# One ring of five row slots for each expert table, in place of a shared ring of ten

## The chip, the core and the metric

The kernel runs on one core of a Trainium2 chip. The metric is the device time of one execution in microseconds (us). The core has five engines that run side by side and meet at semaphores: TensorE (PE, matrix products), VectorE (DVE), ScalarE (ACT), GpSimd (POOL) and SyncE (SP). POOL and SP issue transfers to the core's 16 DMA engines.

## The reference

A two-layer encoder step for 512 prompt positions and 32 sample positions. Each layer adds a mixer (three causal token mixers between two projections) and then a PEER block: for each token, 8 heads pick 16 experts each by product keys, and each picked expert contributes `gelu(x . u) * gate * v`, with one row of 1024 floats from each of two tables in memory.

```python
def peer(h, w_q, sub_keys, expert_u, expert_v):
    q = (t @ w_q).reshape(T, PEER_HEADS, 2, PEER_DHALF)
    s = jnp.einsum('thpd,hpnd->thpn', q, sub_keys)
    ts, ti = lax.top_k(s, PEER_TOPK)
    ...
    best_s, best_j = lax.top_k(cand_s, PEER_TOPK)
    ids = jnp.take_along_axis(cand_i, best_j, axis=-1)
    gates = jax.nn.softmax(best_s, axis=-1)
    ...
        act = jax.nn.gelu(jnp.einsum('td,thkd->thk', xb, expert_u[idb]), approximate=False)
        return jnp.einsum('thk,thkd->td', gtb * act, expert_v[idb])
for l in range(DEPTH):
    xp = xp + mixer(rms_norm(xp, g_mix[l]), ...)
    xp = xp + peer(rms_norm(xp, g_ffn[l]), ...)
    (the same for xs)
```

## The kernel before

The tokens are cut into items: for each layer four prompt tiles of 128 tokens and the 32 sample tokens, ten items in the order of `ORDER` (L27), numbered 0 to 9. Items 4 and 7 are the sample ones; their tokens are laid out four times over the partitions, so each has 32 picks to fetch for u instead of 128.

The main loop runs over n = 0 to 10 and, in each n, over 32 ticks. I call one n a pass. Pass n does the following, spread over its ticks:

- the mixer, the queries and the routing of item n+1 (`mixer`, on all engines; its steps sit at fixed ticks, L21 to L23). On VectorE half of a tick's u rows come before the mixer's part and half behind;
- the u rows of item n: one fetch brings for each of 128 tokens (partitions) the expert_u row of one pick, 128 x 1024 floats, 512 KB. VectorE multiplies it by the token's h in PSUM and sums it up to one dot product per token (`take_row`, L1132, instruction L1137). An item of 128 picks has four in each tick, a sample item one;
- the v rows of an earlier item, by `V_PLAN` (L29): one fetch brings for one token the expert_v rows of its 128 picks, one per partition, 512 KB again. TensorE adds them up with the token's coefficients as weights into the accumulator `acc` (`add_tokens`, L800, matmul L813, two halves of 512 columns, two instructions each). Pass 1 adds item 0, and so on; items 3 and 6 are spread over two passes. In the last pass, 10, there are no u rows and no mixer, and TensorE takes the v rows in pairs: the first halves of both, then the second halves of both.

All fetches are issued by POOL in one list, `FETCHES` (L111): tick by tick, with the u and v fetches of a tick merged evenly (`merged`, L107). Pass 0 has u fetches alone; passes 1, 2, 3, 6 and 9 have four u and four v in most ticks, in turn, and some ticks with five v; passes 4 and 7 have one u and three v or so; passes 5 and 8 have four u and three or four v at first, then only u for three ticks, then two v per tick, then only u; pass 10 has v alone.

Slots: `rows` (L174) holds ten such blocks, `RING = 10` (L14). Fetch number `at` of the list goes to slot `at % RING` (L494), and POOL waits on `s_free` of that slot, the count of rows done there (L507), so it may be ten fetches ahead of the consumers, counted in the order of the list. VectorE or TensorE raises that count with its last instruction on the row (L1138, L817). `landed` (L115) is the consumer's wait for the transfer. At the start, the parameters and keys pass through slots 0 to 3.

Between passes, TensorE turns h of the next item into PSUM (`turn_h`, L782), once the last u row of the item before is done; then ScalarE applies the GELU, VectorE the gates (`weigh`), and TensorE turns the coefficients, which the v rows need.

Of the kernel before, what the change touches and what calls it, by code (L numbers as in the profile page):

```python
# [10 lines left out]
I32 = mybir.dt.int32  # L11

P = 128
RING = 10  # L14
GROUP = 8
TICKS = 32
EPS = 1e-6
# [25 lines left out]
def build(nc, A, O):  # L43
    DEPTH, D = A["g_mix"].shape
    SEQ, LS = A["x_prompt"].shape[1], A["x_sample"].shape[1]
# [63 lines left out]
        return [key for _, _, key in sorted(both)]  # L109

    FETCHES = [key for n in range(ITEMS + 1) for tick in range(TICKS) for key in merged(u_at(n, tick), v_at(n, tick))]  # L111
    AT = {key: i for i, key in enumerate(FETCHES)}
    assert len(AT) == sum(picks(v) + width(v) for v in range(ITEMS))

    def landed(engine, key):  # L115
        engine.wait_ge(s_row[AT[key] % RING], 16 * (AT[key] // RING + 1))

    def done(engine, key):
        engine.wait_ge(s_free[AT[key] % RING], AT[key] // RING + 1)

    def last_u(n):
        return "u", n, picks(n) - 1
# [37 lines left out]
    with ExitStack() as ctx:  # L160
        def sb(name, shape, dt=F32):
            return ctx.enter_context(nc.sbuf_tensor(name, shape, dt))
# [4 lines left out]
        def sem(name):  # L167
            return ctx.enter_context(nc.semaphore(name))
# [2 lines left out]
        w_out = sb("w_out_sb", [P, DC8, D])  # L171
        w_q = sb("w_q_sb", [P, DC8, D])
        keys = sb("keys", [P, HEADS, NK])
        rows = sb("rows", [P, RING, D])  # L174
        xb = sb("x_mix", [P, D])
        x_out = sb("x_out", [P, D])
        hT = sb("hT", [P, DC8, P])
# [139 lines left out]
        s_idf = sem("expert_numbers_made")  # L317
        s_iT = sem("expert_numbers_turned")
        s_idsT = sem("turned_ids_ready")
        s_row = [sem(f"row_landed_{j}") for j in range(RING)]  # L320
        s_free = [sem(f"row_done_{j}") for j in range(RING)]
        s_gelu = sem("gelu_done")
        s_coef = sem("coefficients_made")
        s_cturn = sem("coefficients_turned")
# [160 lines left out]
        @block.gpsimd  # L485
        def _(pool):
            nc.gpsimd.memset(w_pool[:, :, :, :], 0.0).then_inc(s_wpz, 1)
            nc.gpsimd.memset(ident[:, :], 0.0).then_inc(s_const, 1)
            nc.gpsimd.iota(iota_i[:, :], pattern=[[1, TOPK]], base=0, channel_multiplier=0).then_inc(s_const, 1)
            pool.wait_ge(s_const, 2)  # L490
            nc.gpsimd.affine_select(out=ident[:, :], in_=ident[:, :], compare_op=ALU.not_equal, fill=1.0,
                                    base=0, pattern=[[-1, P]], channel_multiplier=1).then_inc(s_const, 1)
            for at, (kind, m, i) in enumerate(FETCHES):
                j = at % RING  # L494
                if kind == "u":
                    if is_sample(m) and i == 0:
                        pool.wait_ge(s_ids, 4 * m + 4)
                    elif i % SPICK == 0:
                        pool.wait_ge(s_ids, 4 * m + i // SPICK + 1)
                    table, index = eu, ids[:, m % 2, i:i + 1]  # L500
                else:
                    if i == 0:
                        pool.wait_ge(s_idsT, m + 1)
                    a, b = place(m, i)
                    table, index = ev, idsT[:, m % 3, LS * a + b:LS * a + b + 1]
                if at >= RING:
                    pool.wait_ge(s_free[j], at // RING)  # L507
                nc.gpsimd.indirect_dma_start(out=rows[:, j, :], out_offset=None, in_=table[:, :],  # L508
                                             in_offset=bass.IndirectOffsetOnAxis(ap=index, axis=0))\
                    .then_inc(s_row[j], 16)  # L510
# [125 lines left out]
        def _(pe):  # L636
# [163 lines left out]
            def add_tokens(some):  # L800
                for half in (0, 512):
                    for _, v, i in some:
                        at = AT["v", v, i]
                        k = GROUPS.index((v, i // GROUP))
                        if half == 0:
                            if i == 0 and v:
                                pe.wait_ge(s_yend, v)
                            if i % GROUP == 0:
                                pe.wait_ge(s_strip, k + 1)
                            landed(pe, ("v", v, i))  # L810
                        a, b = place(v, i)
                        first = (k % 2 * GROUP + i % GROUP + 1) * LS - 1 - b
                        last = nc.tensor.matmul(acc[LS * a:LS * (a + 1), half:half + 512], strip[:, first:first + LS],  # L813
                                                rows[:, at % RING, half:half + 512], start=b == 0, stop=b == LS - 1,
                                                skip_group_check=True)
                        if half:
                            last.then_inc(s_free[at % RING], 1)  # L817

            params()
            pe.wait_ge(s_ones, 1)  # L820
# [17 lines left out]
        def _(dve):  # L838
# [291 lines left out]
                    .then_inc(s_coef, 1)  # L1130

            def take_row(n, r):  # L1132
                j = AT["u", n, r] % RING
                if r == 0:
                    dve.wait_ge(s_h, n + 1)
                landed(dve, ("u", n, r))
                nc.vector.tensor_tensor_reduce(rows[:, j, :], rows[:, j, :], psH[:, :], 1.0, 0.0,  # L1137
                                               ALU.mult, ALU.add, dots[:, n % 2, r:r + 1]).then_inc(s_free[j], 1)  # L1138
# [66 lines left out]
```

## Time and profile before

| | us |
|---|---|
| median of 3 runs | 3589.85 |
| lowest and highest | 3584.56, 3600.21 |
| the profiled execution | 3576.01 |
| its span, first to last instruction | 3574.0 |
| POOL busy in it | 2130.8 |
| PE, DVE, ACT busy | 2430.4, 2261.8, 233.0 |

A page gives for each engine its busy time; the table of waits gives for each engine and line how long it sat idle until what; the timeline gives instructions in order, with the idle time ahead of each in brackets; the table by stretches gives busy times within the bounds of a pass; and for a line with DMAs the time from issue to landing is given. The rows themselves stand below, after the change.

### The profile page before, as it was taken

What the parts mean: (1) busy time and instruction counts of PE and PEld (TensorE: products, weight loads), DVE (VectorE), ACT (ScalarE), POOL (GpSimd) and SP (SyncE); (2) the same over time, 40 slices, a digit from 0 to 9 for tenths busy, and PEclk for the clock granted to TensorE, in tenths of its full rate; (3) what the DMA queues carried; (4) which work ended last, traced back from release to release, by engine and by line L of the source; (5) the groups of instructions that cost most, each with busy time, mean ns of one, the idle gap of its engine ahead of it and who ended that gap; (6) DMA issues with size and microseconds to landing.
All of it is one profiled execution on the core that took longest, in us unless ns stands there. A gap on an engine that the chain in (4) does not pass through costs nothing.

```text
span 3574.0 us, 28559 instructions
## 1 busy us (share of the span) xinstructions
PE 2430.4 (68%) x9498; PEld 978.8 (27%) x9498; DVE 2261.8 (63%) x6062; ACT 233.0 (7%) x446; POOL 2130.8 (60%) x2184
## 2 busy tenths in 40 slices
PE   6243076677677766778877647767887775577788
PEld 5242041314231321315332205231432330111111
DVE  4698965585658553585567795558647759644400
ACT  1001000000000000001010000000110000000000
POOL 0144466576667645576566555567656756677765
PEclk9676589899899878899999877999999988899999
DMA  6167698899899998997998998899799989999999
GB/s 221 71 229 288 222 337 328 343 409 369 309 353 409 362 376 344 362 409 278 343 363 292 354 330 313 337 352 408 294 334 342 330 321 357 369 408 409 409 401 362
DMA packets 331614, 1201.67 MB, mean 336 GB/s; under 512 B 40898, under 2 KB 41290, under 8 KB 329418
## 3 DMA queue, kind: packets, MB, share of 16 engines
q0 software_dynamic: 313344, 1140.99, 84.1%
q1 hardware_dynamic: 18122, 58.85, 4.3%
q8 instruction: 75, 1.23, 0.1%
q14 instruction: 73, 0.60, 0.0%
HBM read 1188.82 MB, written 10.87 MB: 336 GB/s over the span
## 4 chain that ended last, share of the span: by engine, by line
DVE 29%; PE 21%; DMA 20%; POOL 20%; issue 8%; ACT 2%; SPq 0%; DVEq 0%; POOLq 0%; ACTq 0%
POOL rows L508 20%; DMA rows<-in_expert_v,idsT 11%; DVE rows L1137 11%; DMA rows<-in_expert_u,ids 10%; PE acc L813 7%; PE psB L759 4%; DVE work L896 4%; PE psB L674 4%; PE psA L664 3%; DVE work L971 2%; DVE work L969 2%; DVE work L977 2%; PE psA L674 1%; DVE work L1010 1%; DVE work L1015 1%
## 5 line engine op out<-in xcount | busy, mean ns | idle before, releaser
L813 PE MATMUL acc<-rows,strip 128*32 128x512 f32 x4352 | 1677.5, 641 | 561.3 <-DMA rows<-in_expert_v,idsT 556.8
L1137 DVE CUSTOM_DVE_ANT_0 rows<-rows,psH 128x1024 f32<-128x1024 f32 x1088 | 1296.7, 1218 | 866.5 <-DMA rows<-in_expert_u,ids 842.2
L508 POOL DMA_INDIRECT rows<-in_expert_u,ids x1088 | 1056.8, 971 | 732.9 <-issue 295.8
L508 POOL DMA_INDIRECT rows<-in_expert_v,idsT x1088 | 1072.7, 986 | 691.5 <-PE acc L813 366.4
L813 PEld LDWEIGHTS acc<-rows,strip 128*32 128x32 f32 x4352 | 336.6, 114 | 1813.3 <-DMA rows<-in_expert_v,idsT 1018.4
L896 DVE SCALAR_TENSOR_TENSOR work<-zbuf,chan,work 128x128 f32<-128x128 f32 (+1 forms) x900 | 222.0, 324 | 1.6 <-DVE work L917 1.2
L759 PE MATMUL psB<-hT,w_q_sb 128*128 128x128 f32 x1280 | 160.7, 291 | 31.7 <-DVE hT L881 31.7
L759 PEld LDWEIGHTS psB<-hT,w_q_sb 128*128 128x128 f32 x1280 | 157.3, 206 | 49.1 <-DVE hT L881 39.1
L664 PE MATMUL psA<-w_out_sb,yT 128*128 128x512 f32 x320 | 161.4, 658 | 4.9 <-issue 4.9
L674 PEld LDWEIGHTS psB<-hT,w_in_sb 128*128 128x128 f32 x1280 | 154.5, 203 | 18.4 <-issue 14.9
L674 PE MATMUL psB<-hT,w_in_sb 128*128 128x128 f32 (+1 forms) x1280 | 157.7, 287 | 2.6 <-DVE hT L881 2.6
L610 ACT COPY strip<-coefT 128x8 f32<-128x8 f32 x136 | 27.1, 205 | 1941.9 <-PE acc L813 1936.2
L674 PEld LDWEIGHTS psA<-hT,w_in_sb 128*128 128x128 f32 x1280 | 149.3, 197 | 13.5 <-issue 13.5
L674 PE MATMUL psA<-hT,w_in_sb 128*128 128x128 f32 (+1 forms) x1280 | 152.3, 281 | 0.0
L638 PE MATMUL psA<-ident,idf 128*128 128x128 f32 (+1 forms) x10 | 3.8, 376 | 217.3 <-DVEq L1028 217.3
L1144 DVE TENSOR_TENSOR x_out<-acc,x_out 128x1024 f32<-128x1024 f32 (+1 forms) x10 | 12.2, 1221 | 176.6 <-PE acc L813 176.6
L664 PEld LDWEIGHTS psA<-w_out_sb,yT 128*128 128x128 f32 x320 | 65.9, 214 | 90.0 <-issue 86.8
L1137 DVE DVE_READ_ACCUMULATOR2_ANT dots<- 128x1 f32 x1088 | 89.6, 82 | 0.0
L638 PE MATMUL psB<-ident,work 128*128 128x128 f32 (+3 forms) x96 | 20.0, 376 | 92.1 <-ACT work L531 84.8
L724 PE MATMUL psB<-work,ones 128*128 128x128 f32 (+1 forms) x60 | 14.8, 411 | 92.5 <-DVEq L959 92.5
L638 PEld LDWEIGHTS psA<-ident,idf 128*128 128x128 f32 (+1 forms) x10 | 1.6, 155 | 224.7 <-DVEq L1028 221.4
L638 PE MATMUL psA<-ident,work 128*128 128x128 f32 x80 | 19.6, 427 | 61.6 <-ACT work L531 61.6
(144 smaller groups left out, 1242.7 us busy)
## 6 DMA issues: line engine op xcount, KB each, us to landing
w_in_sb<-in_w_in SPq DMA_DIRECT2D x8, 2176.0 KB, 18.4
rows<-in_expert_u,ids POOLq DMA_INDIRECT x1088, 6.9
rows<-in_expert_v,idsT POOLq DMA_INDIRECT x1088, 7.4
w_out_sb<-in_w_out SPq DMA_DIRECT2D x2, 4096.0 KB, 17.3
w_q_sb<-in_w_q SPq DMA_DIRECT2D x2, 4096.0 KB, 23.9
x_out<-x_mid SPq DMA_DIRECT2D x10, 512.0 KB, 7.1
x_mid<-x_mix SPq DMA_DIRECT2D x8, 512.0 KB, 6.7
x_mid<-x_out SPq DMA_DIRECT2D x6, 512.0 KB
```

The lines of the kernel that those rows point to most:

```text
L508: nc.gpsimd.indirect_dma_start(out=rows[:, j, :], out_offset=None, in_=table[:, :], in_offset=bass.IndirectOffsetOnAxis(ap=index, axis=0))\
L638: return nc.tensor.transpose(out, in_, ident[0:n, 0:n])
L664: last = nc.tensor.matmul(psA[:, half:half + 512], yT[:, c, :], w_out[:, c, half:half + 512], start=start and c == chunks[0], stop=stop an ...
L674: last = nc.tensor.matmul(dst[:, c * P:c * P + width(m)], w_in[:, k, o:o + P], hT[:, k, 0:width(m)], start=k == 0 and c % 4 == 0, stop=k = ...
L759: last = nc.tensor.matmul(psB[:, h * P:(h + 1) * P], w_q[:, k, h * P:(h + 1) * P], hT[:, k, :], start=k == 0 and h % 4 == 0, stop=k == DC8 ...
L813: last = nc.tensor.matmul(acc[LS * a:LS * (a + 1), half:half + 512], strip[:, first:first + LS], rows[:, at % RING, half:half + 512], star ...
L896: step(nc.vector.scalar_tensor_tensor(out=zc[:, c, 0:L], in0=z, scalar=w, in1=zc[:, c, 0:L], op0=ALU.mult, op1=ALU.add))
L969: step(nc.vector.max_index(out_i[:, 0:8], out_v[:, 0:8], values))
L971: step(nc.vector.match_replace(r, out_v[:, 0:8], values, LOWEST))
L977: step(nc.vector.max_index(out_i[:, 8:16], out_v[:, 8:16], r))
L1010: step(nc.vector.tensor_tensor(onehot[half], abf[:, half, :, :].unsqueeze(3).to_broadcast([P, 2, TOPK, TOPK]), iota_f[:, 0:TOPK].unsqueeze ...
L1137: nc.vector.tensor_tensor_reduce(rows[:, j, :], rows[:, j, :], psH[:, :], 1.0, 0.0, ALU.mult, ALU.add, dots[:, n % 2, r:r + 1]).then_inc(s ...
```

## The change

Each table gets a ring of its own with five slots: u rows go to slots 0 to 4, v rows to slots 5 to 9. The number of a fetch is now counted within its own table, and so POOL waits for the fifth earlier row of the same table. The order of `FETCHES`, the size of `rows` (ten blocks) and the count of semaphores stay.

```diff
-RING = 10
+RING = 5
@@
-    AT = {key: i for i, key in enumerate(FETCHES)}
+    RINGS = [[key for key in FETCHES if key[0] == kind] for kind in "uv"]
+    AT = {key: i for ring in RINGS for i, key in enumerate(ring)}
+    def slot(key):
+        return AT[key] % RING + RING * (key[0] == "v")
@@
     def landed(engine, key):
-        engine.wait_ge(s_row[AT[key] % RING], 16 * (AT[key] // RING + 1))
+        engine.wait_ge(s_row[slot(key)], 16 * (AT[key] // RING + 1))
     def done(engine, key):
-        engine.wait_ge(s_free[AT[key] % RING], AT[key] // RING + 1)
+        engine.wait_ge(s_free[slot(key)], AT[key] // RING + 1)
@@
-        rows = sb("rows", [P, RING, D])
+        rows = sb("rows", [P, 2 * RING, D])
@@
-        s_row = [sem(f"row_landed_{j}") for j in range(RING)]
-        s_free = [sem(f"row_done_{j}") for j in range(RING)]
+        s_row = [sem(f"row_landed_{j}") for j in range(2 * RING)]
+        s_free = [sem(f"row_done_{j}") for j in range(2 * RING)]
@@
-            for at, (kind, m, i) in enumerate(FETCHES):
-                j = at % RING
+            for key in FETCHES:
+                kind, m, i = key
+                at, j = AT[key], slot(key)
                 ...
                 if at >= RING:
                     pool.wait_ge(s_free[j], at // RING)
```

`add_tokens` and `take_row` take their slot from `slot(...)` in the same way.

No instruction moves; what a fetch waits for does. On POOL, at the start of the v fetches in pass 1 (`row_done_3` is the count of rows done in slot 3), before:

```order
L508 DMA rows<-in_expert_v,idsT 128x1024 [waits row_done_3,turned_ids_ready]
L508 DMA rows<-in_expert_u,ids 128x1024 [waits row_done_4]
L508 DMA rows<-in_expert_v,idsT 128x1024 [waits row_done_5]
L508 DMA rows<-in_expert_u,ids 128x1024 [waits row_done_6]
L508 DMA rows<-in_expert_v,idsT 128x1024 [waits row_done_7]
```

And there with the change, from the same fetch on:

```order
L516 DMA rows<-in_expert_v,idsT 128x1024 [waits turned_ids_ready]
L516 DMA rows<-in_expert_u,ids 128x1024 [waits row_done_3]
L516 DMA rows<-in_expert_v,idsT 128x1024
L516 DMA rows<-in_expert_u,ids 128x1024 [waits row_done_4]
L516 DMA rows<-in_expert_v,idsT 128x1024
L516 DMA rows<-in_expert_u,ids 128x1024 [waits row_done_0]
```

The first v fetches wait for no row any more, and each u fetch waits for a u slot.

On POOL at the end of the program, the last fetches, all of v. Before, the ring goes through ten slots:

```order
L508 DMA rows<-in_expert_v,idsT 128x1024 [waits row_done_9]
L508 DMA rows<-in_expert_v,idsT 128x1024 [waits row_done_0]
L508 DMA rows<-in_expert_v,idsT 128x1024 [waits row_done_1]
L508 DMA rows<-in_expert_v,idsT 128x1024 [waits row_done_2]
L508 DMA rows<-in_expert_v,idsT 128x1024 [waits row_done_3]
```

With the change, through five:

```order
L516 DMA rows<-in_expert_v,idsT 128x1024 [waits row_done_8]
L516 DMA rows<-in_expert_v,idsT 128x1024 [waits row_done_9]
L516 DMA rows<-in_expert_v,idsT 128x1024 [waits row_done_5]
L516 DMA rows<-in_expert_v,idsT 128x1024 [waits row_done_6]
L516 DMA rows<-in_expert_v,idsT 128x1024 [waits row_done_7]
```

Slots 0 to 4 are not used there any more.

## Rows read from the trace of the kernel before

**Rows 1.** The page: shares of the chain that ended last, by engine.
```profile
DVE 29%; PE 21%; DMA 20%; POOL 20%; issue 8%; ACT 2%; SPq 0%; DVEq 0%; POOLq 0%; ACTq 0%
```
**Rows 2.** Waits: who waited for whom, us in total, times, longest.
```profile
DVE rows L1137 <- DMA rows<-in_expert_u,ids: 842.2, 470, 10.7
...
POOL rows L508 <- PE acc L813: 447.6, 205, 14.4
POOL rows L508 <- DVE dots L1137: 287.2, 141, 35.0
```
**Rows 3.** By stretches, with their columns: passes 0, 4, 9 and 10.
```profile
core 0: us, PE busy (x) PEld busy (x) DVE busy (x) ACT busy (x) POOL busy (x), PEclk, DMA share, GB/s
133.00:446.00 313.00, 76.52 (x506) 65.12 (x506) 287.28 (x829) 19.61 (x28) 128.06 (x136) 0.61 0.64 227
...
1620.00:1825.00 205.00, 173.62 (x851) 80.61 (x850) 136.19 (x453) 21.85 (x41) 121.86 (x116) 0.98 0.86 309
...
3067.00:3397.00 330.00, 241.29 (x514) 46.11 (x513) 160.65 (x262) 10.37 (x29) 239.06 (x256) 0.99 1.03 408
3397.00:3567.00 170.00, 147.99 (x515) 32.62 (x513) 3.27 (x5) 5.98 (x21) 112.41 (x120) 0.99 0.99 394
```
**Rows 4.** Line L508 in pass 0 (133 to 446): time from issue to landing.
```profile
DMA to landing us min/median/max: 4.0/6.2/8.4
```
**Rows 5.** The same in pass 10 (3402 to 3574).
```profile
DMA to landing us min/median/max: 6.0/10.1/10.2
```
**Rows 6.** Timeline of POOL, pass 10: start, duration, instruction, [idle before].
```profile
3406.30 0.94 POOL L508 DMA_INDIRECT rows<-in_expert_v,idsT  x1 [7.23 <-PE acc L813]
3407.54 0.94 POOL L508 DMA_INDIRECT rows<-in_expert_v,idsT  x1 [0.30 <-issue]
...
3520.05 0.94 POOL L508 DMA_INDIRECT rows<-in_expert_v,idsT  x1 [0.39 <-PE acc L813]
...
3522.60 0.94 POOL L508 DMA_INDIRECT rows<-in_expert_v,idsT  x1 [0.37 <-PE acc L813]
```
**Rows 7.** Timeline of PE, pass 10: one pair of v rows.
```profile
3432.95 2.33 PE L813 MATMUL acc<-rows,strip 128*32 128x512 f32 x8 [0.17 <-DMA rows<-in_expert_v,idsT]
```
**Rows 8.** Timeline of DVE, pass 0: first and last of 16 u rows.
```profile
190.48 1.21 DVE L1137 CUSTOM_DVE_ANT_0 rows<-rows,psH 128x1024 f32<-128x1024 f32 x1
...
207.60 1.22 DVE L1137 CUSTOM_DVE_ANT_0 rows<-rows,psH 128x1024 f32<-128x1024 f32 x1
```
**Rows 9.** Timeline of POOL, start of pass 2.
```profile
822.70 0.94 POOL L508 DMA_INDIRECT rows<-in_expert_u,ids  x1 [0.30 <-issue]
...
840.28 0.94 POOL L508 DMA_INDIRECT rows<-in_expert_v,idsT  x1 [6.68 <-PE acc L813]
```
**Rows 10.** Timeline of DVE, start of pass 2: first and sixth u row.
```profile
826.12 1.21 DVE L1137 CUSTOM_DVE_ANT_0 rows<-rows,psH 128x1024 f32<-128x1024 f32 x1
...
832.97 1.22 DVE L1137 CUSTOM_DVE_ANT_0 rows<-rows,psH 128x1024 f32<-128x1024 f32 x1 [1.07 <-DMA rows<-in_expert_u,ids]
```
**Rows 11.** Timeline of POOL, pass 4, a u fetch.
```profile
1634.00 0.93 POOL L508 DMA_INDIRECT rows<-in_expert_u,ids  x1 [0.30 <-issue]
```
**Rows 12.** Timeline of PE, pass 4, a batch of three v rows.
```profile
1638.53 1.93 PE L813 MATMUL acc<-rows,strip 128*32 128x512 f32 x12
```
**Rows 13.** Timeline of DVE, pass 4.
```profile
1639.51 1.22 DVE L1137 CUSTOM_DVE_ANT_0 rows<-rows,psH 128x1024 f32<-128x1024 f32 x1 [6.44 <-DMA rows<-in_expert_u,ids]
...
1647.90 0.42 DVE L1075 COPY ubuf<-psB 128x256 f32<-128x256 f32 x1 [6.78 <-PE psB L674]
```
**Rows 14.** Timeline of POOL, ends of waits in passes 4 and 5.
```profile
1801.97 0.93 POOL L508 DMA_INDIRECT rows<-in_expert_v,idsT  x1 [2.46 <-DVE dots L1137]
...
2003.15 0.93 POOL L508 DMA_INDIRECT rows<-in_expert_u,ids  x1 [10.22 <-PE acc L813]
...
2014.06 0.94 POOL L508 DMA_INDIRECT rows<-in_expert_v,idsT  x1 [3.77 <-PE acc L813]
```
**Rows 15.** Timeline of DVE, pass 5: its first u row, and top-k in tick 18.
```profile
1828.88 1.22 DVE L1137 CUSTOM_DVE_ANT_0 rows<-rows,psH 128x1024 f32<-128x1024 f32 x1 [3.79 <-PE psH L638]
...
2029.25 0.89 DVE L966 MAX8 work<-psA 128x8 f32<-128x128 f32 x4 [2.55 <-PE psA L775]
```

More of the change, by code:

```diff
@@ L802, in add_tokens @@
                     for _, v, i in some:
-                        at = AT["v", v, i]
+                        j = slot(("v", v, i))
                         k = GROUPS.index((v, i // GROUP))
@@ L813, in add_tokens @@
                         last = nc.tensor.matmul(acc[LS * a:LS * (a + 1), half:half + 512], strip[:, first:first + LS],
-                                                rows[:, at % RING, half:half + 512], start=b == 0, stop=b == LS - 1,
+                                                rows[:, j, half:half + 512], start=b == 0, stop=b == LS - 1,
                                                 skip_group_check=True)
                         if half:
-                            last.then_inc(s_free[at % RING], 1)
+                            last.then_inc(s_free[j], 1)
             params()
@@ L1132, in take_row @@
             def take_row(n, r):
-                j = AT["u", n, r] % RING
+                j = slot(("u", n, r))
                 if r == 0:
```

## The prediction, made before the change was run

> **What bounds the kernel now.** I read the page first. Its chain that ended last is shared out over VectorE (DVE), TensorE (PE), the DMA and GpSimd (POOL) [rows 1], so no engine bounds the whole program. The table of waits says what ties them together: VectorE sat 842.2 us for rows of expert_u to land, while POOL, which issues all fetches in one order, sat 447.6 us until PE and 287.2 us until VectorE gave a slot back [rows 2]. Those two POOL waits are what this change touches. The table by stretches then tells the passes apart [rows 3]. I call pass n the n-th round of the main loop, the one that consumes the u rows of item n. Pass 0 fetches u rows alone and VectorE is busy for 287 of its 313 us. Pass 4 (an item of 32 picks) takes 205 us for 120 fetches and no engine is full. Pass 9 runs the DMA engines at a share of 1.03 and 408 GB/s. Pass 10 fetches v rows alone, DMA share 0.99, and nothing lies behind it but one sum and one norm: it is the tail.
>
> **What the change does to each fetch.** The order of the 2176 fetches, the instructions and the memory stay as they are. Only the slot of a fetch moves, and so the row that has to be done before it may be issued: before, the fetch ten places back, whatever its table; after, the fifth earlier one of its own table. Counting along the order of fetches, that row lies 9 to 11 places back for 1408 fetches (the alternating stretches of passes 1, 2, 3, 5, 6, 8 and 9), so almost nothing changes there. It lies 5 to 8 places back for 608 and 13 or more for 150. The cost is in the 608, the gain in the 150. Three of the stretches have one kind only: pass 0, pass 10 and the u runs in passes 5 and 8, where the ring simply shrinks from ten to five.
>
> **The unknown: time to landing with five in flight.** From issue to landing a row took 4.0 us at least and 6.2 at the median in pass 0 [rows 4], 10.1 at the median in pass 10 with ten in flight [rows 5]. The 10.1 is the ring's own length: ten rows at the 1.27 us per row of that pass, less the time in which PE uses them. With five in flight it can't be kept. It lies between 4.0 (nothing else in flight) and 6.2 (five to ten in flight). I take the middle, 5.1, and keep both ends.
>
> **Pass 10, the tail.** Before: POOL issues two rows per 2.55 us (3520.05 to 3522.60, each such pair behind a short wait for PE) [rows 6], so 1.275 us per row; PE eats a pair of rows in 2.33 us [rows 7]. After: PE takes rows in pairs, both halves of both. It can finish the first row of a pair only after the second has landed. From the second landing to the first row's release I take 1.1 us (half of the pair's 2.33), and 0.3 us until POOL issues. With five slots and pairs, the odd row of a pair is issued when the pair before the previous one lets go: four rows go through per (1.4 + landing time). That is 6.5/4 = 1.62 us per row at 5.1 us; 1.35 at 4.0; 1.90 at 6.2. For the 118 rows from 3406.30 on that is 118 x (1.62 - 1.275) = 41 us, with ends 9 and 74. At the start of the pass PE is kept from v rows until the coefficients are there: POOL had ten rows issued, stood 7.23 us for PE and went on at 3406.30 [rows 6]. After the change it stops with five, so five rows less are in stock, 5 x 1.27 = 6 us. Nothing is beside this, the end waits for the last v row. **+47 us (15 to 80).**
>
> **Pass 0.** VectorE takes a row each 1.14 us where no mixer work stands between: 16 rows from 190.48 to 207.60 [rows 8], and later in the pass one more run of 20 and one of 12. It lives on stock there: with ten slots stock and issue keep up. After the change only five are in stock and the rest come at (0.3 + 5.1 + 1.2)/5 = 1.32 us, 1.54 at 6.2, and POOL's own 1.24 at 4.0 (spacing of its issues, [rows 6]). Past the stock the three runs hold 11 + 15 + 7 = 33 rows, x 0.18 = 6 us (3 to 13). In the ticks with 4 to 9 us of mixer work on VectorE between four rows, five slots are enough: four are refilled within 0.3 + 3 x 1.24 + 5.1 = 9.1 us, against 4.6 us of rows and over 4 of work. **+6 us.** The two u runs of passes 5 and 8 (8 fetches each whose row is now five back) cost some 2 us each, **+4 us** (2 to 8).
>
> **Starts of passes.** Each pass opens with four u fetches in a row, then u and v in turn. The fifth earlier u is then a row that VectorE has only just taken. At the start of pass 2 the sixth u was issued at 822.70 and taken on landing, 832.97 [rows 9, 10]; it would now wait for the first u of the pass, taken from 826.12 on for 1.2 us, and be issued at 827.6, 4.9 us later. Landing in 5.1 to 6.2 us it comes at 832.7 to 833.8, up to 1 us late, and right behind it on VectorE stands the reciprocal that starts the next item's norm. POOL itself makes up for it: it stood 6.68 us before 840.28 anyway [rows 9]. At the start of pass 1 the same sum gives 2 us. Nine starts at 1.2 us: **+11 us** (4 to 18).
>
> **Passes 4 and 7**, one u to about three v. The fifth earlier v is six or seven fetches back. v rows are used late there, in a batch of three after each stretch of projection on PE, and POOL is in order: behind a blocked v stands the next u. The v fetches before 1634.00 would wait for v rows that PE takes in its batch from 1638.53 on, the first done about 1639.6 [rows 12], so the u fetch of 1634.00 [rows 11] would be issued at 1642.5 after two v, 8.5 us later. VectorE took it on landing at 1639.51 [rows 13] and then idled till 1647.90 for PE; so of the 8.5 only 1 to 2 arrive. Over ticks 3 to 19 I find three or four such places, 6 us per pass, **+12 us** (2 to 30). One place in each alternating pass with five v to four u in a tick loses one issue of 1.24 us at a stall: **+5 us** (0 to 8).
>
> **What it gives back.** In ticks 20 to 31 of pass 4 POOL waits 1.1 to 2.5 us in each tick for a u row that VectorE takes late, though older v slots are free (2.46 us before 1801.97) [rows 14]; VectorE is full there, so the tick doesn't shrink, but POOL may run further ahead. PE then finishes the last v rows sooner, and the first row of pass 5, which waited 3.79 us for PE [rows 15], comes 3 us earlier, the norm 5. **-10 us** for passes 5 and 8 together (-20 to 0). In ticks 16 to 18 of pass 5 POOL waits 10.22 us for a v row with u slots free [rows 14]. The wait goes, but VectorE then waits for PE's scores at 2029.25 anyway (2.55 us) [rows 15]: worth nothing at the end.
>
> **Sum:** 47 + 6 + 4 + 11 + 12 + 5 - 10 = 75 us. The profiled execution took 3576.0 us (span 3574.0, 2 us around it), so it would take 3651. The median of the runs lies 13.8 us above the profiled one; carried over, 3589.85 + 75 = **3665 us**.
>
> **Rivals.**
> (a) *Landing is short.* If a row lands in 4.0 us whenever five are in flight [rows 4], the terms are 15 + 3 + 2 + 8 + 10 + 5 - 10 = 33: 3623 us. It decides if the median landing in pass 10 falls under 4.5. For it: those 4.0 us rows were issued after a pause; against it: only after a pause. The Trainium skill (DMA: Bandwidth & Descriptors, Anatomy of one DMA) gives a fixed 2.0 us plus the bytes over 436 GB/s, which for a row of 512 KB is an estimate of 3.2 us; with it pass 10 would be at POOL's pace and this case the result. The trace has no landing under 4.0 and does not agree.
> (b) *The decoupling pays.* POOL's waits that vanish in pass 5 are 10.2 + 3.8 us [rows 14] and one more of 3.7 and in pass 4 some 19, so 73 us with passes 8 and 7. If VectorE and PE were held by POOL in all of them, with losses at 43, it ends at 3560 us. It decides if the top-k of tick 18 starts with the rows and not with PE. Against it: the 2.55 us wait for PE [rows 15], and full VectorE in ticks 20 to 31.
> (c) *Nothing at the end.* Most fetches keep their distance, and DMA at a share of 1.03 [rows 3] might be the limit that hides all, the tail too: 3590 to 3607 us. For it: 408 GB/s in pass 9. Against it: pass 10 has no other work that could hide a shorter ring.
> (d) *Stalls pile up.* Landing at 6.2 or more and late u rows on the mixer's path in passes 4 and 7 at their upper end: 80 + 13 + 8 + 18 + 30 + 8 - 5 = 152, 3742 us.
>
> **How the numbers follow.** Forecast 65%, (a) 11%, (b) 6%, (c) 10%, (d) 8%. The landing ends alone give 3623 and 3715; I add some on both sides, 3610 to 3735 us, leaving out (b), (c) and part of (d). A measurement of this kernel can tell about 0.5% (18 us) from no change. Faster by more: 6%, all (b). Within: 10%, case (c). Slower: 84%.
>
> **What the profile after would show.** Pass 10: POOL waits for PE before most pairs, POOL's mean spacing 1.6 us, landing near 5, DMA share near 0.8, the pass 40 to 50 us longer. Pass 0: waits of VectorE for u landings, none before. Passes 1, 2, 3, 6, 9 within 3 us of before but for their first ticks. Pass 4 some 6 us longer, pass 5 shorter or the same, with the 10.22 us wait gone. I am wrong if pass 10 grows by under 15 us, or if passes 4, 5, 7 and 8 lose or gain more than 20 us each.

## The result and the profile after

| | before | after |
|---|---|---|
| median (lowest to highest), us | 3584.81 (3569.77 to 3600.21), 10 runs | 3703.00 (3688.04 to 3716.38), 10 runs |
| profiled execution, its span | 3576.01, 3574.0 | 3711.17, 3709.0 |

The ratio is 1.0329, 95% interval 1.0304 to 1.0353: 118 us slower by the medians, 135 us between the two profiled executions (that of before was 9 us under its median, that of after 8 us over). The forecast was 3665 us, 75 us slower, with 3735 as the upper end. The sign and the largest place were right; the growth was short by 43 us (118 against 75), while the forecast time lay 38 us under the median, since the median of before moved from 3589.85 to 3584.81 with more runs.

The chain that ended last and the waits, answering [rows 1, 2]:

```profile
DMA 26%; PE 22%; DVE 22%; POOL 19%; issue 9%; ACT 2%; SPq 0%; DVEq 0%; POOLq 0%; ACTq 0%
```
```profile
DVE rows L1145 <- DMA rows<-in_expert_u,ids: 919.4, 508, 12.0
...
POOL rows L516 <- PE acc L821: 573.2, 246, 13.6
...
POOL rows L516 <- DVE dots L1145: 330.3, 186, 41.0
```

POOL's waits for a slot (the two POOL lines together) grew from 734.8 to 903.5 us, and the chain has 6 points more of DMA: work now waits for rows that were issued late.

To place the time I compare pass by pass. A pass lasts from VectorE's first u row of it to that of the next pass; pass 10 from its first v row on PE to its last. The growth over before, in us, worked out from these starts in the two timelines:

| pass | 0 | 1 | 2 | 3 | 4 | 5 | 6 | 7 | 8 | 9 | 10 |
|---|---|---|---|---|---|---|---|---|---|---|---|
| after | 11.6 | 4.0 | 4.9 | 4.3 | 14.6 | 5.5 | 11.8 | 11.8 | 7.0 | 5.1 | 55.9 |

Every pass grew; the eleven add up to 136.5 us, and 1.4 were gained ahead of pass 0. The table by stretches for passes 0, 4, 9 and 10 (columns as in [rows 3]): pass 9 keeps its rate of 409 GB/s, pass 4 falls from 309 to 287, pass 10 from 394 to 298.

```profile
133.00:456.00 323.00, 76.95 (x506) 64.99 (x506) 288.10 (x824) 19.61 (x28) 122.73 (x132) 0.61 0.62 213
1644.00:1867.00 223.00, 183.63 (x869) 85.03 (x867) 136.10 (x454) 21.85 (x41) 121.47 (x118) 0.95 0.79 287
3141.00:3476.00 335.00, 242.16 (x514) 46.21 (x513) 161.16 (x262) 10.37 (x29) 240.23 (x255) 0.98 1.03 409
3482.00:3702.00 220.00, 164.25 (x512) 33.08 (x510) 1.63 (x2) 2.88 (x14) 115.29 (x123) 0.97 0.86 298
```

**Pass 10.** Landing time of the fetches, against 6.0/10.1/10.2 in [rows 5]:

```profile
DMA to landing us min/median/max: 4.5/5.5/6.6
```

POOL's and PE's timelines there (start, duration, instruction, idle before), against [rows 6, 7]:

```profile
3562.90 0.94 POOL L516 DMA_INDIRECT rows<-in_expert_v,idsT  x1 [0.60 <-PE acc L821]
3564.26 0.94 POOL L516 DMA_INDIRECT rows<-in_expert_v,idsT  x1 [0.43 <-issue]
3566.59 0.94 POOL L516 DMA_INDIRECT rows<-in_expert_v,idsT  x1 [1.39 <-PE acc L821]
3567.83 0.94 POOL L516 DMA_INDIRECT rows<-in_expert_v,idsT  x1 [0.30 <-issue]
3570.27 0.94 POOL L516 DMA_INDIRECT rows<-in_expert_v,idsT  x1 [1.50 <-PE acc L821]
```
```profile
3561.56 2.56 PE L821 MATMUL acc<-rows,strip 128*32 128x512 f32 x8 [0.54 <-DMA rows<-in_expert_v,idsT]
3565.26 2.53 PE L821 MATMUL acc<-rows,strip 128*32 128x512 f32 x8 [1.14 <-DMA rows<-in_expert_v,idsT]
```

POOL waits for PE and PE for a landing, pair after pair: a loop of latencies in which nobody is full. POOL issues the last 115 rows in 195.0 us, 1.70 us each; before it took 146.3 us, 1.27 each. So 118 rows x 0.42 us make 50 of the 55.9 us, and about 6 are left for the smaller stock. (Counted by PE's rows instead, 9.9 us are lost in the first two ticks and 0.38 us with each later row. That is less than 0.42 because before, PE used up its stock first and so took 1.32 us per row on average from there on, not 1.27.)

A slot is away for 8.0 us on average from issue to release: 5.55 until the row lands and 2.4 until PE lets go. Then 0.5 us pass until POOL issues into it, and (8.0 + 0.5)/5 = 1.70 us.

**Pass 0.** VectorE's first u rows, against [rows 8] (issue to landing had a median of 5.7 us):

```profile
194.90 1.22 DVE L1145 CUSTOM_DVE_ANT_0 rows<-rows,psH 128x1024 f32<-128x1024 f32 x1
...
197.31 1.22 DVE L1145 CUSTOM_DVE_ANT_0 rows<-rows,psH 128x1024 f32<-128x1024 f32 x1 [1.18 <-DMA rows<-in_expert_u,ids]
...
199.56 1.22 DVE L1145 CUSTOM_DVE_ANT_0 rows<-rows,psH 128x1024 f32<-128x1024 f32 x1 [1.02 <-DMA rows<-in_expert_u,ids]
```

The stock ends with the sixth row of the pass (194.90); the seventh is awaited (197.31). In the whole pass VectorE waits 17 times and 11.7 us for landings; before, never.

**Pass 4.** POOL, then VectorE, then PE, at ticks 10 and 11, the worst place:

```profile
1715.28 0.94 POOL L516 DMA_INDIRECT rows<-in_expert_v,idsT  x1 [0.30 <-issue]
1727.45 0.94 POOL L516 DMA_INDIRECT rows<-in_expert_v,idsT  x1 [11.23 <-PE acc L821]
1728.69 0.94 POOL L516 DMA_INDIRECT rows<-in_expert_v,idsT  x1 [0.30 <-issue]
1729.94 0.94 POOL L516 DMA_INDIRECT rows<-in_expert_u,ids  x1 [0.31 <-issue]
```
```profile
1735.90 1.22 DVE L1145 CUSTOM_DVE_ANT_0 rows<-rows,psH 128x1024 f32<-128x1024 f32 x1 [3.97 <-DMA rows<-in_expert_u,ids]
```
```profile
1715.74 1.62 PE L732 MATMUL psB<-work,ones 128*128 128x128 f32 x6 [6.11 <-DVEq L967]
1717.15 7.52 PE L672 MATMUL psA<-w_out_sb,yT 128*128 128x512 f32 x12
```

PE holds five v rows while it first idles 6.11 us for VectorE and then does a step of the mixer. POOL stands before the sixth v, and the u fetch behind it is issued 14.1 us later after the start of the pass than before; VectorE takes the row on landing. And at the end of the pass, where I had booked a gain (POOL, then PE):

```profile
1850.36 0.93 POOL L516 DMA_INDIRECT rows<-in_expert_v,idsT  x1 [0.30 <-issue]
1859.68 0.94 POOL L516 DMA_INDIRECT rows<-in_expert_v,idsT  x1 [8.38 <-PE acc L821]
1860.92 0.94 POOL L516 DMA_INDIRECT rows<-in_expert_u,ids  x1 [0.30 <-issue]
```
```profile
1855.38 0.48 PE L646 MATMUL psA<-ident,idf 128*128 128x128 f32 x1 [6.61 <-DVEq L1036]
1855.78 6.46 PE L821 MATMUL acc<-rows,strip 128*32 128x512 f32 x20
```

PE waits in tick 30 for the expert numbers of the next item with five v rows in hand (the x20 behind it are these rows, four instructions each). The v fetch stalls 8.38 us, and the first u fetches of pass 5 stand behind it.

**Pass 5.** The 10.22 us wait of [rows 14] is gone, and VectorE waits for PE's scores instead, 7.20 us where it was 2.55 [rows 15]:

```profile
2072.30 0.89 DVE L974 MAX8 work<-psA 128x8 f32<-128x128 f32 x4 [7.20 <-PE psA L783]
```

### The profile page after: what moved, and what is told of

It is laid out like the page before. It is cut to its first block, busy times and chain, and to the rows that moved or that the text cites. A ratio compares the mean times of both kernels' runs of the same rounds, so it can differ in the third digit from the quotient of the medians.

```text
span 3709.0 us, 28558 instructions
## 1 busy us (share of the span) xinstructions
PE 2484.6 (67%) x9498; PEld 995.3 (27%) x9498; DVE 2265.3 (61%) x6062; ACT 232.9 (6%) x446; POOL 2127.7 (57%) x2184
## 4 chain that ended last, share of the span: by engine, by line
DMA 26%; PE 22%; DVE 22%; POOL 19%; issue 9%; ACT 2%; SPq 0%; DVEq 0%; POOLq 0%; ACTq 0%
POOL rows L516 19%; DMA rows<-in_expert_v,idsT 14%; DMA rows<-in_expert_u,ids 11%; PE acc L821 8%; DVE rows L1145 8%; PE psB L767 4%; PE psB L682 3%; PE psA L672 3%; DVE work L904 3%; PE psA L682 2%; DVE work L979 1%; DVE work L977 1%; DVE work L985 1%; DVE work L1018 1%; DVE work L1023 1%
## 5 line engine op out<-in xcount | busy, mean ns | idle before, releaser
L821 PE MATMUL acc<-rows,strip 128*32 128x512 f32 x4352 | 1718.1, 647 | 608.5 <-DMA rows<-in_expert_v,idsT 604.1
L682 PEld LDWEIGHTS psB<-hT,w_in_sb 128*128 128x128 f32 x1280 | 153.6, 202 | 17.0 <-issue 13.6
L646 PE MATMUL psB<-ident,work 128*128 128x128 f32 (+3 forms) x96 | 20.5, 384 | 96.0 <-ACT work L539 90.4
```

The lines of the kernel that those rows point to most:

```text
L646: return nc.tensor.transpose(out, in_, ident[0:n, 0:n])
L682: last = nc.tensor.matmul(dst[:, c * P:c * P + width(m)], w_in[:, k, o:o + P], hT[:, k, 0:width(m)], start=k == 0 and c % 4 == 0, stop=k = ...
```

## The experiments

The experiments give each fetch a slot by a rule written as a table `SLOT`, and the wait counts the rows done in that slot; the order of the fetches, the ten blocks and all instructions are those of before. `PASSES` is `FETCHES` with the number of the pass beside each fetch. With `SPLIT` empty every fetch would get the slot that it has in the kernel before.

```diff
+SPLIT = {10}
+U_SLOTS = 5
...
-    AT = {key: i for i, key in enumerate(FETCHES)}
+    AT, SLOT = {}, {}
+    used, last = [0] * RING, [-1] * RING
+    for i, (n, key) in enumerate(PASSES):
+        own = range(U_SLOTS) if key[0] == "u" else range(U_SLOTS, RING)
+        j = min(own if n in SPLIT else range(RING), key=lambda s: last[s])
+        SLOT[key], AT[key] = j, used[j]
+        used[j], last[j] = used[j] + 1, i
```

| kernel | median us | ratio to before (95%) | worked out, us |
|---|---|---|---|
| e1 rings in pass 10 | 3635.51 | 1.0136 (1.0101 to 1.0171) | +49 |
| e2 the same, v rows singly | 3622.49 | 1.0114 (1.0081 to 1.0148) | +41 |
| e3 rings in passes 0 to 9 | 3650.71 | 1.0182 (1.0148 to 1.0217) | +65 |
| e4 rings in passes 4, 7 | 3620.16 | 1.0110 (1.0076 to 1.0145) | +39 |
| e5 rings in pass 0 | 3597.22 | 1.0029 (1.0007 to 1.0052) | +10 |
| e6 rings in passes 5, 8 | 3598.92 | 1.0032 (1.0010 to 1.0053) | +11 |
| e7 ten slots, free choice | 3504.30 | 0.9777 (0.9748 to 0.9806) | -80 |
| e8 pass 10, six slots for v | 3615.41 | 1.0078 (1.0049 to 1.0107) | +28 |
| e9 e7, v at most five | 3630.87 | 1.0130 (1.0091 to 1.0168) | +47 |
| e10 e7, u at most five | 3524.99 | 0.9827 (0.9787 to 0.9867) | -62 |
| e11 free choice, second table | 3483.85 | 0.9721 (0.9692 to 0.9750) | -100 |
| e12 rings in passes 1, 2, 3, 6, 9 | 3598.47 | 1.0038 (1.0016 to 1.0059) | +14 |

The last column is the ratio's distance from 1 times some 3585 us; the before of these runs had medians of 3583 to 3586. Growth by pass, for the profiled execution of each:

| pass | 0 | 1 | 2 | 3 | 4 | 5 | 6 | 7 | 8 | 9 | 10 |
|---|---|---|---|---|---|---|---|---|---|---|---|
| e1 | 0.1 | -2.7 | 1.7 | 12.3 | -1.2 | -3.1 | 13.5 | -1.9 | 1.4 | -0.1 | 54.7 |
| e2 | -0.2 | -2.9 | -0.4 | 3.5 | -0.9 | 0.7 | 1.2 | -1.8 | 0.0 | -0.1 | 45.2 |
| e3 | 9.0 | 2.5 | 5.3 | 8.1 | 10.4 | 3.5 | 11.3 | 12.9 | 5.6 | 5.0 | 0.5 |
| e4 | -0.3 | -1.9 | 1.2 | 10.0 | 16.3 | 1.2 | 1.9 | 12.4 | -0.9 | 0.3 | -0.5 |
| e5 | 11.8 | -1.3 | 2.5 | 14.1 | 0.0 | 0.4 | 13.2 | -3.5 | 0.1 | -0.2 | -0.4 |
| e6 | 0.1 | 0.4 | 2.6 | 7.2 | -0.3 | 4.2 | 1.4 | -3.0 | 4.8 | 4.8 | 0.1 |
| e7 | -0.2 | -19.5 | -11.9 | -14.3 | -1.4 | -7.0 | -8.8 | -3.5 | -8.6 | 0.0 | -0.1 |
| e8 | -0.2 | -0.3 | 0.5 | 0.4 | -0.3 | 0.0 | 14.5 | -0.6 | 2.2 | -0.1 | 26.5 |
| e9 | 0.1 | 1.5 | 2.6 | 4.0 | 13.6 | 2.5 | 12.8 | 8.5 | 2.4 | 0.6 | 0.1 |
| e10 | -0.1 | -15.3 | -13.0 | -9.4 | -0.4 | -5.4 | -9.5 | -4.6 | -1.9 | 6.2 | 0.2 |
| e11 | -0.1 | -21.5 | -15.6 | -11.2 | -2.3 | -10.7 | -15.4 | -4.9 | -10.5 | 0.0 | -0.4 |
| e12 | 0.0 | -2.1 | 5.3 | 4.0 | -0.5 | 1.3 | 15.1 | -3.4 | -3.3 | 5.6 | 0.6 |

These are one execution each. Where a kernel leaves a pass and the one ahead of it as they were, passes 3 and 6 apart, the entry still differs from 0 by up to 3.5 us. Passes 3 and 6 vary by up to 14.5 us from one execution to another for a reason outside the rings. e8 is the kernel before up to pass 10, and its pass 6 has 14.5 us. The first 60 us of pass 6 by stretches, e8's here; in before the granted clock there was 0.73:

```profile
2153.00:2213.00 60.00, 52.87 (x272) 41.58 (x274) 27.39 (x48) 5.98 (x11) 27.74 (x30) 0.56 0.80 286
```

These passes open with narrow matmuls for the sample item, 64 of them in 10.76 us in e8's timeline and in 8.89 in that of before:

```profile
2167.25 10.76 PE L686 MATMUL psB<-hT,w_in_sb 128*128 128x32 f32 x64
```
```profile
2167.96 8.89 PE L674 MATMUL psB<-hT,w_in_sb 128*128 128x32 f32 x64
```

In e2, e4 and e6, whose granted clock in these 60 us was 0.71 to 0.73, pass 6 grew by 1.2 to 1.9 us; in e1, e5 and e8, with 0.56, by 13.2 to 14.5. None of the six has rings in that pass. So growth in passes 3 and 6 is read with this in mind, and the ratios, which rest on several executions, weigh more.

### The tail: e1, e2, e8

e1 is the diff above.

> The shared ring of ten in passes 0 to 9, own slots (five for v) in pass 10 alone. Theory A (the short ring in the tail costs what pass 10 shows, and nothing hides it): pass 10 grows by 56 us as in the changed kernel, the whole by 52 to 58 us, ratio to before near 1.015. Rival B (pass 10 is longer only because the passes before it left POOL less far ahead): pass 10 grows by under 20 us.

Pass 10 alone carries 54.7 us of the profiled growth, with the landing time of after; e3, everything but pass 10, has 0.5 there. So theory A held and rival B fell. The two ratios add up to 49 + 65 = 114 us (each uncertain by 12) against 118 of the whole change: no part hides behind another, as far as these intervals tell. For e2:

```diff
-                    some = 2 if n == ITEMS else 1
+                    some = 1
```

> As e1, but PE takes the v rows of pass 10 one by one in place of pairs. Theory A1 (a pair lets go of its first row only after the second has landed, so five slots work like four): one row per (1.4 + 5.5)/5 = 1.38 us in place of 1.66, the growth of pass 10 falls from 56 to some 15 to 25 us. Rival A2 (the cost is the depth of five against the landing time alone): pass 10 stays at 1.6 to 1.7 us per row, or gets longer, since single rows keep PE longer.

Landing time in pass 10 of e2:

```profile
DMA to landing us min/median/max: 4.5/5.8/7.2
```

Taking rows singly saved 9.5 us of 54.7, not the most of it, so pairing was not the cause on which my formula had put it. What counts is how long a slot is away, whatever holds it. On average over the last 116 rows a slot is held for 7.9 us in e1 and 7.75 in e2, from issue to release, and 0.54 and 0.33 us pass until POOL issues into it: 8.5/5 = 1.70 and 8.1/5 = 1.62 us per row. POOL's own spacing over these rows is 1.69 in e1 and 1.61 in e2. A row taken singly is away nearly as long: it is let go some 0.5 us sooner after its landing, but lands some 0.3 us later. This is rival A2's rate. For e8, `U_SLOTS = 4` in e1:

> Rings apart in pass 10 alone, but six slots for v and four for u, which has no rows there. Theory: a slot is held 0.3 + 5.8 + 2.2 = 8.3 us per row, so six slots pass a row each 1.38 us: pass 10 grows by 118 x (1.38 - 1.275) = 12 us and 4 to 6 more for the smaller stock, 15 to 20 us instead of 55; landing stays near 5.8. Rival (landing grows with each row that is in flight, so that a sixth slot buys little): landing at 7 or more and pass 10 still 40 us longer.

Landing in pass 10 of e8, and its stretch:

```profile
DMA to landing us min/median/max: 5.0/6.1/7.0
```
```profile
3417.00:3607.00 190.00, 156.59 (x512) 32.93 (x504) 1.28 (x1) 2.88 (x14) 114.24 (x122) 0.98 0.93 343
```

One slot more takes the growth from 54.7 to 26.5 us. That is more than the 15 to 20 expected: the slots are held 8.3 us from issue to release (7.9 in e1; landing is 0.6 later) where I had put 8.0, and 0.5 us pass until the next issue where I had put 0.3, so (8.3 + 0.5)/6 = 1.47 us per row and not 1.38. POOL's spacing is 1.47. The rule (time away)/(slots) is in part arithmetic, because the time away is measured in the same rows. What the runs add is that it hardly changes between five slots and six, 8.5 and 8.8 us, so that there a slot less costs nearly its full share. With ten slots it is 12.8 us; at how many slots the gain ends was not tried.

### The passes before: e3, e4, e5, e6, e12

Each is e1 with another `SPLIT`: {0, ..., 9}, {4, 7}, {0}, {5, 8}, {1, 2, 3, 6, 9}.

> Own rings of five in passes 0 to 9, all ten slots for v in pass 10. Theory A: passes 0 to 9 grow by 79 us as in the changed kernel and pass 10 by 0 to 5, ratio near 1.020. Rival: the losses of the passes depend on each other, and the whole gains or loses other than 60 to 80 us by the medians.

> Own rings in passes 4 and 7 alone. Theory C (in these passes POOL is stopped by a v row that PE can't take yet, and the next u and the next pass stand behind it): passes 4 and 7 grow by 26 us together, passes 5 and 8 by under 6, ratio near 1.008. Rival (the prediction's own: 12 us in passes 4 and 7, given back by 10 at the starts of passes 5 and 8): ratio 1.000 to 1.002.

In e3 passes 0 to 9 grow by 74 us in the profile and by 65 (53 to 78) by the ratio, where 79 were expected.

In e4 passes 4 and 7 grow by 16.3 and 12.4 us, and passes 5 and 8 behind them don't shrink (1.2 and -0.9). The waits within pass 4 of e4, and of before:

```profile
POOL rows L520 <- PE acc L825: 71.6, 21, 12.5
```
```profile
POOL rows L508 <- PE acc L813: 36.3, 10, 7.1
...
POOL rows L508 <- DVE dots L1137: 18.3, 12, 2.5
```

The 18.3 us for VectorE went, as I had read; 35 us for PE came in their place, longest 12.5. The rival, which was my prediction, fell.

> Rings of five in pass 0 alone; elsewhere a fetch takes the slot whose row stands farthest back in the order of fetches. In the profile of the change pass 0 grew by 11.6 us, and where the rings hold from pass 0 to 9 it grew by 9.0. My theory (stock of five instead of ten, landing at 5.7 us): 9 to 12 us in pass 0, VectorE waits for u rows to land there, nothing in any later pass but what the clock adds: ratio 1.0025 to 1.004. Rival (the rows that come late are made good in pass 1, where DMA and PE set the pace): pass 0 grows, pass 1 shrinks by as much, ratio 1.000.

The pass grows by 11.8 us and pass 1 gives back 1.3 at most, which is within the differences of passes that nothing changed. The ratio is within the 1.0025 to 1.004 expected, though its interval does not exclude less.

> Rings of five in passes 5 and 8 alone. These passes grew by 5.5 and 7.0 us in the profile of the change, where passes 4 and 7 ahead of them were also split. Theory: the wait of 10.2 us of POOL in tick 16 goes and gives nothing, since VectorE waits for PE's scores there, and the u runs cost 2 to 3 us each: 3 to 7 us per pass, ratio 1.002 to 1.004. Rival (decoupling pays once passes 4 and 7 don't leave v rows behind): both passes shrink by 3 to 10 us, ratio 0.995 to 0.998.

Passes 5 and 8 grow by 4.2 and 4.8 us. Growth stands at 3.5 us in tick 15 of both (the u runs), drops to -2.3 in tick 17, where POOL's long wait had been, and is 3.6 and 4.1 again at tick 18: VectorE waits for the scores.

```profile
2043.55 0.89 DVE L978 MAX8 work<-psA 128x8 f32<-128x128 f32 x4 [7.38 <-PE psA L787]
```

> Rings of five in the passes where u and v come in turn, 1, 2, 3, 6 and 9, and shared slots elsewhere. In the profile of the change they grew by 4.0, 4.9, 4.3, 11.8 and 5.1 us (6 with a lower clock at its start). Theory (starts of passes and ticks with five v): 3 to 6 us each, 18 to 26 us in all, and up to 13 for a lower clock in pass 3 or 6: ratio 1.005 to 1.010. Rival (the growth there came from the passes ahead of them): 0 to 8 us, ratio 1.000 to 1.002.

Passes 2, 3 and 9 grow by 5.3, 4.0 and 5.6 us, pass 1 by -2.1; pass 6 has a clock of 0.59 at its start and tells nothing. The ratio, 1.0038, gives 14 us (6 to 21), under the 18 to 26 expected. By the ratios the parts are 49 + 39 + 10 + 11 + 14 = 123 us, each uncertain by 8 to 12, against 118.

### Is it the separation or the length? e7, e9, e10, e11

The rings do two things: the tables no longer wait for each other, and neither may hold more than five. e7 takes the first alone. Every fetch takes, out of all ten, the slot whose row was done first by the trace of before; the choice is a fixed table of 2176 digits.

```diff
+    for key, digit in zip(FETCHES, SLOTS):
+        j = int(digit, 16)
+        SLOT[key], AT[key] = j, used[j]
+        used[j] += 1
```

> Ten slots for both tables, and each fetch takes the slot whose last row was done first in the trace of the kernel before, whatever its table: no fetch waits behind a late row of the other table while another slot is free, and no table is held to five. This is the decoupling without the short rings. Theory (the waits of POOL for the other table are worth nothing, since PE and VectorE wait for each other there): ratio 0.997 to 1.002, with some 30 us of POOL's 734.8 us of waits gone. Rival (b) of the prediction: what the separate rings cost was only their length, the decoupling itself pays: 15 to 35 us less, ratio 0.990 to 0.996, in passes 4, 5, 7 and 8.

Both readings were too timid: 80 us faster, POOL's waits for slots down from 734.8 to 675.0 us, and most of it not where rival (b) had it (passes 4, 5, 7, 8 give 20.5 us) but in passes 1, 2 and 3 with 45.7, pass 3 in spite of a lower clock (0.66 against 0.74). Ticks 16 and 17 of pass 1 show why. POOL in before:

```profile
649.25 0.94 POOL L508 DMA_INDIRECT rows<-in_expert_u,ids  x1 [0.30 <-issue]
660.84 0.94 POOL L508 DMA_INDIRECT rows<-in_expert_v,idsT  x1 [10.66 <-PE acc L813]
662.08 0.94 POOL L508 DMA_INDIRECT rows<-in_expert_u,ids  x1 [0.30 <-issue]
```

VectorE and PE in before:

```profile
667.26 1.22 DVE L1137 CUSTOM_DVE_ANT_0 rows<-rows,psH 128x1024 f32<-128x1024 f32 x1 [10.54 <-DMA rows<-in_expert_u,ids]
```
```profile
648.44 10.29 PE L759 MATMUL psB<-hT,w_q_sb 128*128 128x128 f32 x64 [7.37 <-DVE hT L881]
658.66 3.62 PE L813 MATMUL acc<-rows,strip 128*32 128x512 f32 x20
```

The same place in after, POOL and VectorE:

```profile
662.62 0.94 POOL L516 DMA_INDIRECT rows<-in_expert_u,ids  x1 [0.31 <-issue]
674.17 0.94 POOL L516 DMA_INDIRECT rows<-in_expert_v,idsT  x1 [10.61 <-PE acc L821]
675.41 0.94 POOL L516 DMA_INDIRECT rows<-in_expert_u,ids  x1 [0.31 <-issue]
```
```profile
680.54 1.22 DVE L1145 CUSTOM_DVE_ANT_0 rows<-rows,psH 128x1024 f32<-128x1024 f32 x1 [10.19 <-DMA rows<-in_expert_u,ids]
```

PE waits 7.37 us for VectorE, then has the queries to compute for 10.29 us, and holds five v rows meanwhile (the x20). Separate rings change nothing: the sixth v still has no slot, and since POOL issues in one order, the u fetch behind it waits as well, with u slots free. In e7 the v fetches take the slots that VectorE gives back, and the longest stop there is 3 us (in these rows L1168 is VectorE's u row and L844 PE's v row):

```profile
639.34 0.94 POOL L539 DMA_INDIRECT rows<-in_expert_v,idsT  x1 [1.62 <-DVE dots L1168]
643.35 0.94 POOL L539 DMA_INDIRECT rows<-in_expert_u,ids  x1 [3.07 <-PE acc L844]
```

This agrees with what the Trainium skill says (DMA: Bandwidth & Descriptors, Anatomy of one DMA): the DMA engines don't wait on semaphores, any such wait happens on the issuing sequencer before dispatch. A wait for one table's slot is thus a wait for all that this engine issues.

Two more kernels test the length directly. e9 is e7 with one wait ahead of each v fetch of passes 1 to 9, e10 the same for u:

```diff
+                if kind == "v" and key in CAPPED:
+                    done(pool, ("v", m, i - 5) if i >= 5 else ("v", m - 1, (picks if kind == "u" else width)(m - 1) + i - 5))
```

> The ten slots of e7 with its table of slots, and one wait more: in passes 1 to 9 a v fetch also waits until the fifth earlier v row is done, so that v never holds more than five slots, while u may hold the rest. In the trace of e7 v held up to eight (nine in passes 4 and 7), and 194 v fetches of passes 1 to 9 were issued before their fifth earlier v row was done, by up to 13.6 us. Theory (a ring of five for v stops POOL while PE works on scores and projections, and the u fetches stand behind it): the gain of e7 in ticks 10 to 18 of passes 1, 2, 3 and 6 goes and passes 4 and 7 grow: 55 to 100 us above e7, ratio to before 0.993 to 1.005. Rival (it is u that has to be free of five): within 20 us of e7, ratio 0.978 to 0.984.

> The same with u in place of v: in passes 1 to 9 a u fetch also waits for the fifth earlier u row, and v may hold the rest. In e7 202 u fetches were issued before theirs was done, 135 of them in passes 5 and 8, by up to 15 us. Theory: passes 5 and 8 lose their u runs (3 us each) and nine starts of passes 2 to 5 us each: 15 to 40 us above e7, ratio 0.982 to 0.989. Rival (u needs the slots as much as v): 55 us above e7 or more, ratio 0.993 or higher.

A cap of five on v costs 3630.87 - 3504.30 = 127 us and undoes all of e7's gain and more, beyond my 55 to 100; u keeps all its freedom there and it helps nothing. A cap of five on u costs 21 us. The table of slots was not made anew for the caps, but that is not what costs: matched fetch by fetch in e9's trace, 476 us of POOL's waits in passes 1 to 9 end with the fifth earlier v row, and under 20 us are for a slot while another was free. Held against e7, e9's passes 1 to 8 are longer by 21, 15, 18, 15, 10, 22, 12 and 11 us. The waits of e7, and of e9:

```profile
POOL rows L539 <- DVE dots L1168: 350.1, 189, 35.0
POOL rows L539 <- PE acc L844: 324.9, 198, 8.9
```
```profile
POOL rows L543 <- PE acc L848: 520.0, 258, 13.9
...
POOL rows L543 <- DVE dots L1172: 245.6, 119, 35.0
```

POOL in e9, at the place of pass 1 shown above:

```profile
662.32 0.94 POOL L543 DMA_INDIRECT rows<-in_expert_v,idsT  x1 [11.12 <-PE acc L848]
```

The stop is back. It is the v table that needs more than five slots while PE is at the mixer; e7 gives it up to eight, and up to nine in passes 4 and 7. It also puts most of the growth of passes 4 and 7 on the v ring: with the cap on v alone they grow over before by 13.6 and 8.5 us, against 14.6 and 11.8 in after.

> As e7, with the slots chosen by the same rule from the trace of e7 in place of the trace before; 1763 of 2176 fetches take another slot. Theory (e7's choice was made for times that had moved by up to 77 us, so some fetches still wait for a row while another slot is free): 0 to 25 us less than e7, ratio 0.971 to 0.978. Rival (what is left of POOL's waits is for rows that no other slot could have replaced): e7 to within 10 us.

The result is 20 us less than e7 and 2.8% under before: 3483.85 us, the fastest version here. It beats both kernels with the same memory and the same instructions but for their waits.

## Why the prediction was right, and where it was short

- **Sign, order of the parts, rivals.** Slower, with the tail as the largest part: held. (c), nothing at the end, fell with e1 and e3, whose ratios exclude 1. (a), short landing, needed under 4.5 us at the median; it was 5.5. The estimate for a row from the Trainium skill (3.2 us; DMA: Bandwidth & Descriptors, Anatomy of one DMA) is not reached by any landing that these traces recorded: in pass 10 of after the shortest took 4.5 us, and in all runs 3.9. (d), stalls that pile up, had one half right: landing stayed under its 6.2 us, but late rows in passes 4 and 7 did pile up. The measured 3703 us lies midway between my 3665 and its 3742.
- **Pass 10, +47.** Measured 54.7 to 55.9 in profiles, 49 (36 to 61) by e1's ratio. The rate was 1.70 us per row where 1.62 had been forecast, 0.08 x 118 = 9 us more; the 6 us for the smaller stock fit. That the rate came so close is in part luck, because the formula had two errors that cancel. It had a slot away for 1.4 us and the landing, 6.9 us with the measured 5.5, and let four rows through in that time because of the pairs: 1.73 us per row. In the trace a slot is away for 8.5 us, and all five take part: 1.70. Without pairs the same working gave 1.38 for e2, which was measured at 1.61.
- **Pass 0, +6.** 11.6 to 11.8 in profiles, 10 (3 to 19) by e5. Mis-sized: the rate past the stock was taken at a landing time of 5.1 where 5.7 was measured, and the stock of five was treated as full whenever a run begins. The growth stands at 5.2 us at tick 5, climbs from tick 10 to 14.3 at tick 17 and is 10.7 at tick 18, where VectorE waits for PE anyway.
- **u runs of passes 5 and 8, +4.** 3.5 us each by tick 15 in e6, 9 for both at the passes' ends. The term was half of what it measured. The vanished wait of 10.22 us was worth nothing, as forecast.
- **Starts of passes, +11, and ticks with five v, +5.** Five of the nine starts and all those ticks lie in the passes of e12, 5 x 1.2 + 5 = 11 us; e12 shows 14 (6 to 21), 4 to 5.6 us in each of passes 2, 3 and 9. The size held within that interval, though my sign "within 3 us of before" for these passes did not.
- **Passes 4 and 7, +12 (2 to 30).** This step failed: 28.7 us in e4's profile, 39 (27 to 52) by its ratio. I followed one blocked v and let "only 1 to 2" of its 8.5 us arrive. At that place, in tick 4, it held: in after the u fetch is issued 8.8 us later after the start of the pass, VectorE takes the row 8.2 us later, and takes the next one only 1.7 us later. What failed was to price the other places like it. The stalls come one after another: VectorE's row is 5.7 us late at tick 6 and 6.4 at tick 9, the v wait of 11.2 us follows, and at tick 11 it is 12.6 late. What had been slack at the first place was used up at the second. Pass 4 was to grow by some 6 us and grew by 14.6.
- **The credit, -10.** It fell: pass 5 was to be shorter or the same and grew by 5.5 us in after, and behind the rings of e4 passes 5 and 8 give 1.2 and -0.9. I saw the VectorE waits of ticks 20 to 31 go, and did not look at what PE holds in tick 30. The mistake in it is general: "v slots are free" was read off the shared ring, and with five they are not.
- **Rival (b), 3560 us.** Fell for this change, yet its idea was half right and I gave the wrong reason against it. Waits of POOL that another slot can spare it do cost: e7 is worth 80 us. But a fixed half for each table does not remove them while one engine issues both in order, and the cap of five on v takes more than the whole gain (e9).

What was missed, measured minus forecast: passes 4 and 7 with the credit 28.7 - 2 = 27 us by the profile and 37 by the ratio, pass 0 and the u runs 11, the tail 2 to 9; 43 us were missing by the medians. So the total stayed in its range although the account of passes 4, 5, 7 and 8 was wrong, because the range left room for it and the tail, nearly half of the growth, was close.

## What to carry to other kernels

Splitting a shared ring does not separate two streams whose fetches are issued in one order: a full ring stops both, and each stream has lost the slots that the other didn't use. (Whether issuing them from two engines would separate them was not tried, nor was another split than five and five ahead of pass 10.) For a stage that lives on fetches alone the time per row is (time a slot is away)/(slots), and here the time away fell from 12.8 us at ten slots to 8.8 at six, but only to 8.5 at five. Where consumers pause at different times, give slots to whichever is held up, by choosing for each fetch the slot that comes free first; the table for it comes from a trace, and a second round on the new trace gave 20 us more. Follow a delayed fetch through several stalls before calling part of its delay absorbed.

## What the runs showed of the hardware

In pass 10 the landing time of a 512 KB row has a median of 5.5 us with five slots, 6.1 with six and 10.1 with ten [rows 5], while the DMA engines move 298, 343 and 394 GB/s. (The trace has the landing of all 128 rows in after, of 21 in e8 and of 25 in before, always those of the same slots.) At five the DMA engines still show a busy share of 0.86 while they move a quarter less than at ten, so that share says little on whether more in flight would bring more.

TensorE's granted clock in the first 60 us of passes 3 and 6 was between 0.54 and 0.74 of full speed on average in different executions; in that stretch it steps between its two levels, 1.2 and 2.4 GHz. PE was busy for 50 to 53 of the 60 us in every one of them. Where the average was 0.54 to 0.56 the pass was 12 to 14.5 us longer; what decides it was not tried here.
